# First feed-forward: tiles 0 and 1 take six chunks of h1 each before either takes the last two, and VectorE makes the low words of panels 12 to 14 alone

## The chip, the cores and the metric

The kernel runs on the eight cores of one Trainium2 chip. Each core has a TensorE (PE in the profile; its weight loads are PEld), a VectorE (DVE), a ScalarE (ACT), a GpSimd (POOL) and a SyncE (SP), which here only issues DMAs. The metric is the device time of the slowest core in microseconds (us); less is better. The cores don't talk to each other.

## The reference, cut to what matters

Two transformer blocks follow each other over 512 tokens of width 1024. Only the middle of the first block is touched by the change:

```python
x  = x + concatenate([a, p], axis=-1) @ w_out
h2 = rms_norm(x, norm2_g)            # y = x * rsqrt(mean(x*x) + 1e-6) * g
x  = x + (silu(h2 @ w_gate) * (h2 @ w_up)) @ w_down
```

Here `a` is the attention's output, `p` that of the pooling, `w_gate` and `w_up` are 1024 x 2816, and `w_down` is 2816 x 1024. All is float32.

## The kernel before

Each core computes the last result for 64 tokens of its own, and for what these need a window of 194 tokens (`WIN`). Activations lie with features on the 128 partitions, in chunks of 128 features: x1 and h1 have eight chunks, 0 to 7. All weights come as one stream of panels, 1 MB each, 16 blocks of 128 x 128, which SyncE loads in order into a ring of three slots in the first block.

To keep float32's precision, each weight of the first block is split into a high and a low word (`w_hi`, `w_lo`), and so is each activation. ScalarE writes the high words of a panel in two pieces (`high_part`, 1152 and 896 columns). The low words are the panel less its high words, by subtraction: VectorE does the first 1152 columns (`low_first`, line 1428 in `low_words`), and the other 896 are done by GpSimd (`low_part`, line 549) or by VectorE (`low_rest`), as the list `BY_VECTOR` says. Before, VectorE does both from panel 15 on, GpSimd the 896 columns of all earlier panels. The split words have three places (`PARTS`), so panel i + 3 is split when the tile that uses panel i last is done; `PREP` lists at which tile that is, and `prepare` does it.

TensorE's step is `split_step`: a matmul of the block's high word with both words of a chunk (388 columns, line 624), and one of its low word with the chunk's high word (194 columns, line 625). The two are called a pair in the text. The stages at hand are out1 (eight tiles, m = 0 to 7, the projection by `w_out`), ffn1 (22 tiles, each with a gate half and an up half, in two PSUM banks) and down1.

While out1 runs, VectorE and ScalarE go through a loop over m = 0 to 8. VectorE adds tile m to x (`residual`: line 1609 adds the PSUM bank and x, line 1611 adds the half that ScalarE copied to `low`, and signals `taken`); then it makes the low word of h1's chunk m - 1 (line 1460, signals `h_lo`) and adds that chunk's square to `sum_sq` (line 1411); then it prepares a panel, after m = 1, 3, 5 and 7 (panels 11, 12, 13 and 14). ScalarE does the high words beside it. h1 isn't yet divided by its root mean square: the sum of squares goes through a matmul on TensorE (`norm_stat`, line 659), a root on ScalarE (line 1102) and a reciprocal on VectorE (line 1423), and the factor is applied to the result of ffn1 (line 1636).

In ffn1, tile f uses panel 12 + f. Its 16 pairs are the two halves of eight chunks; chunks 0 to 5 of both halves come first, then chunks 6 and 7. Tile 0 waits for each chunk by `h_lo`, and the statistic stands behind tile 0. A tile opens when its two banks are free (`open_tile`): there are four such banks, tile 0 has banks 2 and 3, tile 1 has 0 and 1, tile 2 has 2 and 3 again. Tile 1 opens when VectorE has taken the last tile of out1; tile 2 opens when VectorE has taken tile 0 of ffn1, which is line 1634 and stands behind the reciprocal in VectorE's program. After that VectorE scales, subtracts panel 15 + f's low words around ScalarE's Silu, and writes the split product g1 (lines 1634 to 1644).

Of the kernel before, what the change touches and what calls it, by code (L numbers as in the profile page):

```python
# [32 lines left out]
KC = D // P  # L33
F = 2816
FC = F // P
OWN = T // CORES
HALO = 127 + 2 + 1
WIN = OWN + HALO
# [18 lines left out]
PER_PANEL = 16  # L57
PANEL = PER_PANEL * P
SLOTS = 3
PARTS = 3  # L60
# [10 lines left out]
def offsets(parts):  # L71

    first, at = {}, 0
    for name, n in parts:
        first[name] = at
        at += n
    return first, at
# [6 lines left out]
FIRST, BLOCKS = offsets([("k", 4 * KC), ("q", 4 * KC), ("v", 4 * KC), ("u", 4 * KC), ("out1", KC * KC),  # L84
                         ("ffn1", 2 * FC * KC), ("down1", FC * KC), ("k2", KC), ("v2", KC), ("q2", 4 * KC),
                         ("conv", 12 * KC), ("gate", 2 * KC * KC), ("mix", 8 * KC), ("out2", KC * KC),
                         ("ffn2", 2 * FC * KC), ("down2", FC * KC)])
PANELS = BLOCKS // PER_PANEL

TILE, TILES = offsets([("k", 4), ("q", 4), ("v", 4), ("u0", 1), ("heads0", 1), ("u1", 1), ("heads1", 1), ("u2", 1),  # L90
                   ("u3", 1), ("heads2", 1), ("pool", 4), ("heads3", 1), ("out1", KC), ("ffn1", FC), ("down1", KC), ("k2", 1),
                   ("v2", 1), ("q2", 1), ("conv", 3), ("gate", 4), ("branch0", 1), ("pv2", 1), ("branch1", 1), ("branch2", 1),
                   ("branch3", 1), ("out2", 1), ("ffn2", FC // 2), ("down2", 1)])
# [52 lines left out]
SPLIT1 = FIRST["k2"] // PER_PANEL  # L146
# [28 lines left out]
def places():  # L175


    bank, before, used, at = [], [], [-1] * BANKS, 0
    for n in range(TILES):
        if n in (TILE["q"], TILE["q"] + 1):  # L180

            bank.append(S_BANK + n - TILE["q"])
            before.append(-1)
            continue
        width = 2 if TILE["ffn1"] <= n < TILE["down1"] or n in (TILE["out2"], TILE["down2"]) else 1
        at += -at % width
        b = at % BANKS
        bank.append(b)
        before.append(max(used[b:b + width]))
        used[b:b + width] = [n] * width  # L190
        at += width
    return bank, before


BANK_OF, BEFORE = places()
# [21 lines left out]
TURN_AT, TURN_AT2 = 5, 4  # L217


BY_VECTOR = [*range(FIRST["ffn1"] // PER_PANEL + PARTS, SPLIT1)]  # L220
EVENTS = [("half", 0, -1), ("made", 0, 0)]
for _j in range(1, GROUPS_MIX):
    EVENTS += [(what, _j - (what == "turned"), ((_j - 1) * KC + k) // HEAD_STEPS)
# [19 lines left out]
def two_blocks(nc):  # L243
# [22 lines left out]
    def sb(name, shape, dt=F32, on=es):  # L266
        return on.enter_context(nc.sbuf_tensor(name, shape, dt))

    def sem(name):
        return es.enter_context(nc.semaphore(name))  # L270

    ps = es.enter_context(nc.psum_tensor("ps", [P, 8, 512], F32))
# [71 lines left out]
    h1s = sb("h1s", [P, KC, 2, WIN], F32R, on=feeding)  # L344
# [46 lines left out]
    mm_done, taken = sem("mm_done"), sem("taken")  # L391
# [8 lines left out]
    h_lo = sem("h_lo")  # L400
# [48 lines left out]
    def adds_before(norm):  # L449

        return (KC - 1) * NORMS.index(norm)
# [19 lines left out]
    with es, nc.Block() as block:  # L471
# [70 lines left out]
        def _(pool):  # L542
# [38 lines left out]
            for i in range(first_out + 1, SPLIT1):  # L581
                if i not in BY_VECTOR:
                    low_part(i)
# [7 lines left out]
        def _(pe):  # L591
# [7 lines left out]
            def open_tile(n):  # L599
                if BEFORE[n] >= 0:  # L600
                    pe.wait_ge(taken, BEFORE[n] + 1)
# [18 lines left out]
            def split_step(out, first, x, i, start, stop):  # L620

                slot, c = parts(first, i, True)
                n = x.shape[-1]
                pe.matmul(out[:, 0:2 * n], w_hi[:, slot, c], x, start=start, stop=False)  # L624
                return pe.matmul(out[:, 0:n], w_lo[:, slot, c], x[:, 0, :], start=False, stop=stop)  # L625
# [35 lines left out]
            def norm_stat(name, n, columns=()):  # L661
                pe.wait_ge(sq_added, adds_before(name) + KC - 1)
                stat(name, mean_all, sum_sq[:, 0:n], columns)
# [157 lines left out]
            for t, g in enumerate(GROUPS):  # L821
                n = TILE["pool"] + t
# [15 lines left out]
            made_by = {a: PV_TILE[a] for a in range(3)} | {4 + g: TILE["pool"] + t for t, g in enumerate(GROUPS)}  # L838
            made_by[3] = PV_TILE[3]
            split_tiles("out1", mix1, {i: (taken, n + 1) for i, n in made_by.items()}, list(made_by))  # L840
            for f in range(FC):
                n = TILE["ffn1"] + f
                open_tile(n)

                for e, i in [(e, i) for some in (range(KC - 2), range(KC - 2, KC)) for e in range(2) for i in some]:
                    if f == 0:
                        pe.wait_ge(h_lo, i + 1)
                    ins = split_step(ps[:, BANK_OF[n] + e, :], FIRST["ffn1"] + 2 * KC * f + e * KC, h1s[:, i, :, :], i,
                                     i == 0, i == KC - 1)
                ins.then_inc(mm_done, 1)  # L850
                if f == 0:
                    norm_stat("norm2", WIN)
            split_tiles("down1", g1, {i: (g_ready, i + 1) for i in range(FC)})


# [3 lines left out]
            for i, c in enumerate((slice(0, P), slice(P, WIN))):  # L859
                out = bank(TILE["v2"])[0:c.stop - c.start, i * P:(i + 1) * P]  # L860
                for k in range(KC):
                    ins = pe.matmul(out, h1[:, k, c], weight(FIRST["v2"] + k), start=k == 0, stop=k == KC - 1)
# [20 lines left out]
            def full_step(out, x, b, start, stop):  # L883

                return pe.matmul(out, x, weight(b, 4), start=start, stop=stop)  # L885
# [91 lines left out]
            n = TILE["pv2"]  # L977
            open_tile(n)
            for h in range(HEADS):
# [4 lines left out]
                ins = pe.matmul(out, v2[0:WIN - P, 1, c], pt2[0:WIN - P, h, 1, :], start=False, stop=True)  # L984
# [10 lines left out]
            n = TILE["out2"]  # L995
            open_tile(n)
            for i, (k, half) in enumerate(OUT2_STEPS):
                if k % 4 == 0:
                    pe.wait_ge(merged_ready, k // 4 + 1)
                ins = full_step(ps[0:F2, BANK_OF[n] + half, :], merged[:, k, :], FIRST["out2"] + 4 * i, k == 0, k == KC - 1)  # L1000
# [18 lines left out]
            n = TILE["down2"]  # L1019
# [9 lines left out]
            for f in range(FC):  # L1029
# [4 lines left out]
                for half in range(2):  # L1034
                    ins = full_step(half_of_output(half), g2[:, f, :], FIRST["down2"] + KC * f + 4 * half, False, f == FC - 1)
# [8 lines left out]
        def _(act):  # L1044
# [26 lines left out]
            def prepare(n, pieces=(0, 1)):  # L1071

                for i in PREP[n]:
                    for piece in pieces:
                        high_part(i, piece)
# [28 lines left out]
            def norm_root(name, out, e, columns=(), bank=STAT_BANK):  # L1104
                act.wait_ge(stat_done, STAT[name] + 1)
                for rows, c in columns:
                    root(rs_col[rows, c], ps[rows, TURN_BANK, c], e)
                root(out, ps[:, bank, 0:out.shape[-1]], e).then_inc(rooted, 1)
# [112 lines left out]
            for t, g in enumerate(GROUPS):  # L1221
                n = TILE["pool"] + t
# [10 lines left out]
            for m in range(KC + 1):  # L1233
                if m < KC:
                    second_half(TILE["out1"] + m)
                if m:
                    norm_chunk("norm2", TILE["out1"] + m - 1, m - 1, x1, h1s[:, m - 1, 0, :], h_hi)
                if m < KC:
                    prepare(TILE["out1"] + m)
            norm_root("norm2", rs[:, 0:WIN], 0)  # L1240
            for f in range(FC):
                second_half(TILE["ffn1"] + f)
# [15 lines left out]
            for i in range(2):  # L1258
                ins = act.activation(h1s2[:, i, :, 0, :], h1[:, 4 * i:4 * i + S, WIN - C2:WIN], ACT.Copy)
# [118 lines left out]
            n = TILE["down2"]  # L1378
# [7 lines left out]
        def _(dve):  # L1386
            class Steps:

                n = 0
# [28 lines left out]
            def factor(name, *roots):  # L1418

                s = STAT[name]  # L1420
                dve.wait_ge(rooted, s + 1)
                for r in roots:
                    ins = dve.reciprocal(r, r)
                ins.then_inc(factored, 1)
                dve.wait_ge(factored, s + 1)
# [9 lines left out]
            def low_rest(i):  # L1435

                if i - 1 not in BY_VECTOR:
                    dve.wait_ge(lo_rest, i)
# [3 lines left out]
            def low_part(i):  # L1442
                low_first(i)
                if i in BY_VECTOR:
                    low_rest(i)
# [7 lines left out]
            def prepare(n):  # L1453

                for i in PREP[n]:
                    low_part(i)
# [69 lines left out]
            for i in range(3):  # L1526
                n = KC * WPAD >> (i + 1)
# [49 lines left out]
            for u in range(UNITS + LAG):  # L1577
                if u < UNITS:
                    n = unit1(u)[2]
                    late = int(u >= EARLY)  # L1580
# [35 lines left out]
            for m in range(KC + 1):  # L1616
                if m < KC:
                    residual("out1", m, xw[:, m, PAD:PAD + WIN])
                if m:
                    dve.wait_ge(h_hi, m)  # L1620
                    normed_low(h1s[:, m - 1, 1, :], x1[:, m - 1, :], "norm2", m - 1, h1s[:, m - 1, 0, :])\
                        .then_inc(h_lo, 1)
                    add_square("norm2", WIN, m - 1)
                if m < KC:
                    prepare(TILE["out1"] + m)
            factor("norm2", rs[:, 0:WIN])
            for f in range(FC):
                n = TILE["ffn1"] + f
# [27 lines left out]
            for i in range(2):  # L1656
                ins = dve.tensor_tensor(h1s2[:, i, :, 1, :], h1[:, 4 * i:4 * i + S, WIN - C2:WIN], bits(h1s2[:, i, :, 0, :]),
                                        ALU.subtract)
# [74 lines left out]
            for h in range(HEADS):  # L1733
# [13 lines left out]
                i = slice(h % 4, h % 4 + 1)  # L1747
# [210 lines left out]
```

## Time and profile before

| what | value |
|---|---|
| three timed runs | 499.35, 500.58 and 500.60 us; median 500.58 |
| the profiled execution's own time | 500.42 us |
| span of its slowest core (6), first to last instruction | 498.1 us |
| spans of the eight cores | 492.6 to 498.1 us |
| busy share: PE, PEld, DVE, ACT, POOL | 93%, 68%, 63%, 54%, 10% |
| mean granted TensorE clock, core 6 | 0.987 of full speed |
| HBM read | 115.36 MB, 232 GB/s over the span |

The profile is of one execution, on its slowest core. The span leaves out what lies before the first and after the last instruction, 2.3 us here. The granted clock is given as a share of full speed: 1.00 is 2.4 GHz, 0.50 is 1.2 GHz. Between 300 and 390 us and between 405 and 485 us the DMA engines are busy nearly all the time.

### The profile page before, as it was taken

The numbers are of one execution on the slowest core, as the hardware profiler recorded it, in microseconds if no ns is written. First come the engines' busy times: TensorE is split into PE (matmuls) and PEld (weight loads), VectorE is DVE, ScalarE is ACT, GpSimd is POOL, SyncE is SP. The second block draws the span as 40 slices with busy tenths as digits, with TensorE's granted clock in tenths as the row PEclk, the third lists the DMA queues.
The fourth block names the chain that finished last, engine by engine and source line by source line (L and its number), as shares of the span: only waits on it lengthen the run. The fifth ranks groups of instructions, "written<-read, shape, count | busy, mean of one in ns | idle before, by whom it ended". The sixth has DMA issues, their size and how long they took to land.

```text
span 498.1 us, 6875 instructions; the slowest of 8 cores (492.6 to 498.1 us)
## 1 busy us (share of the span) xinstructions
PE 464.0 (93%) x2520; PEld 339.2 (68%) x2520; DVE 312.9 (63%) x612; ACT 267.0 (54%) x534; POOL 49.7 (10%) x42
## 2 busy tenths in 40 slices
PE   1997899996987999999999999999999999999993
PEld 1786666674987999999999999744443344444431
DVE  1588856587597888888874673566634256666310
ACT  2689632475476676676654554455341376555220
POOL 0313310067442000000000000000000000000000
PEclk9997999999998999999999999999999999999998
DMA  7985420332445656665675749999999469999992
GB/s 163 345 272 200 153 101 0 114 110 86 170 176 173 236 205 225 252 224 211 243 238 207 236 173 330 326 338 336 344 334 347 151 196 316 335 333 340 347 340 93
DMA packets 17959, 116.06 MB, mean 233 GB/s; under 512 B 2367, under 2 KB 2945, under 8 KB 4609
## 3 DMA queue, kind: packets, MB, share of 16 engines
q1 hardware_dynamic: 17927, 115.63, 68.6%
q8 instruction: 20, 0.33, 0.3%
q14 instruction: 12, 0.10, 0.1%
HBM read 115.36 MB, written 0.26 MB: 232 GB/s over the span
## 4 chain that ended last, share of the span: by engine, by line
PE 76%; DVE 7%; ACT 6%; DMA 6%; issue 3%; SPq 1%; DVEq 0%; ACTq 0%
PE ps L624 22%; PE ps L885 19%; PE ps L894 10%; PE ps L625 10%; PE ps L705 4%; DMA late_ring<-weights 3%; DMA ring<-weights 3%; ACT w_hi L1069 2%; PE ps L783 2%; PE ps L608 2%; DVE w_lo L1428 2%; DVE x L1611 1%; PE ps L806 1%; DVE sum_sq L1411 1%; PE ps L792 1%
## 5 line engine op out<-in xcount | busy, mean ns | idle before, releaser
L624 PE MATMUL ps<-h1s,w_hi 128*128 128x388 f32 x352 | 103.5, 366 | 4.7 <-DVE h1s L1460 4.7
L1428 DVE TENSOR_TENSOR w_lo<-ring,w_hi 128x896 fp32r<-128x896 f32 (+2 forms) x75 | 92.3, 1242 | 8.6 <-ACT w_hi L1069 8.5
L1069 ACT ACTIVATE w_hi<-ring 128x1152 fp32r<-128x1152 f32 (+1 forms) x90 | 92.1, 1045 | 3.8 <-DMA ring<-weights 3.8
L625 PE MATMUL ps<-h1s,w_lo 128*128 128x194 f32 x352 | 89.2, 253 | 0.0
L624 PEld LDWEIGHTS ps<-h1s,w_hi 128*128 128x128 f32 x352 | 67.0, 190 | 5.2 <-DVE h1s L1460 5.2
L625 PEld LDWEIGHTS ps<-h1s,w_lo 128*128 128x128 f32 x352 | 68.1, 194 | 0.0
L624 PE MATMUL ps<-g,w_hi 128*128 128x388 f32 x176 | 51.0, 362 | 0.0
L549 POOL TENSOR_TENSOR w_lo<-ring,w_hi 128x896 fp32r<-128x896 f32 x15 | 35.7, 2382 | 97.1 <-ACT w_hi L1069 96.9
L625 PE MATMUL ps<-g,w_lo 128*128 128x194 f32 x176 | 44.4, 252 | 0.0
L894 PE MATMUL ps<-w_hi,h2s 128*66 128x512 f32 x88 | 41.2, 490 | 0.0
L625 PEld LDWEIGHTS ps<-g,w_lo 128*128 128x128 f32 x176 | 33.6, 191 | 0.0
L1814 DVE SCALAR_TENSOR_TENSOR f_cv<-ps,vec,f_cv 128x64 f32<-128x64 f32 x88 | 17.9, 276 | 24.2 <-ACT f_cv L1346 24.2
L624 PEld LDWEIGHTS ps<-g,w_hi 128*128 128x128 f32 x176 | 33.1, 188 | 0.0
L678 PE MATMUL ps<-w_hi,hks 128*128 128x512 f32 x64 | 22.1, 420 | 10.4 <-DVE w_lo L1468 10.4
L1193 ACT ACTIVATE probs<-probs,neg_max 96x384 f32<-96x384 f32 (+2 forms) x24 | 13.6, 565 | 25.7 <-DVE neg_max L1556 25.6
L1150 ACT ACTIVATE low<-ps 128x194 f32<-128x194 f32 (+1 forms) x24 | 7.8, 330 | 35.4 <-PE ps L625 31.1
L885 PE MATMUL ps<-late_ring,h 128*66 128x512 f32 (+1 forms) x52 | 24.5, 593 | 0.0
L624 PE MATMUL ps<-hws,w_hi 128*128 128x388 f32 (+1 forms) x64 | 24.0, 427 | 0.0
L1346 ACT ACTIVATE f_cv<-ps,vec 128x64 f32<-128x64 f32 x44 | 10.2, 315 | 25.3 <-PE ps L931 25.3
L894 PE MATMUL ps<-w_hi,h1s 128*66 128x512 f32 (+1 forms) x56 | 23.6, 462 | 0.0
L705 PE MATMUL ps<-w_hi,hks 128*128 128x512 f32 x64 | 23.6, 417 | 0.0
L678 PEld LDWEIGHTS ps<-w_hi,hks 128*128 128x128 f32 x64 | 12.8, 200 | 13.9 <-DVE w_lo L1468 10.4
(218 smaller groups left out, 859.7 us busy)
## 6 DMA issues: line engine op xcount, KB each, us to landing
ring<-weights SPq DMA_DIRECT2D x65, 1024.0 KB, 6.6
late_ring<-weights SPq DMA_DIRECT2D x19, 1024.0 KB, 15.8
more_ring<-weights SPq DMA_DIRECT2D x12, 1024.0 KB, 15.0
last_slot<-weights SPq DMA_DIRECT2D x6, 1024.0 KB, 14.4
xk<-x_keys SPq DMA_DIRECT2D x3, 512.0 KB, 12.1
bias<-rel_bias SPq DMA_DIRECT2D x1, 1470.0 KB
bias_late<-rel_bias SPq DMA_DIRECT2D x1, 882.0 KB
xw<-x_window SPq DMA_DIRECT2D x1, 840.0 KB, 15.4
```

The source lines that it names most:

```text
L549: pool.tensor_tensor(w_lo[:, i % PARTS, c], slot(place(i)[0])[:, c], bits(w_hi[:, i % PARTS, c]), ALU.subtract).then_inc(lo_rest, 1)
L624: pe.matmul(out[:, 0:2 * n], w_hi[:, slot, c], x, start=start, stop=False)
L625: return pe.matmul(out[:, 0:n], w_lo[:, slot, c], x[:, 0, :], start=False, stop=stop)
L678: ins = pe.matmul(bank(TILE["k"] + i), hks[:, k, e, t], w[:, slot, c], start=k == 0 and j == 0, stop=k == KC - 1 and j == 2)
L705: ins = pe.matmul(bank(n), hks[:, k, e, t], w[:, slot, c], start=k == 0 and j == 0, stop=k == KC - 1 and j == 2)
L885: return pe.matmul(out, x, weight(b, 4), start=start, stop=stop)
L894: ins = pe.matmul(out, x, w[:, n % W2, c], start=start and j == 0, stop=False)
L1069: act.activation(w_hi[:, i % PARTS, c], slot(place(i)[0])[:, c], ACT.Copy).then_inc(hi_done, 1)
L1193: act.activation(p, p, ACT.Exp, scale=-1.0, bias=neg_max[0:n, u % 4:u % 4 + 1], accum_out=exp_sum[0:n, u % 4:u % 4 + 1]).then_inc(done, 1)
L1346: act.activation(f_cv[:, g % 2, j, :], ps[:, S_BANK + g % 2, j * F2 + 2:j * F2 + 2 + OWN], ACT.Copy, scale=col("fconv", 4 * FC + j % 2 * F ...
L1428: return dve.tensor_tensor(w_lo[:, i % PARTS, c], slot(place(i)[0])[:, c], bits(w_hi[:, i % PARTS, c]), ALU.subtract)
L1814: dve.scalar_tensor_tensor(o, x, col("fconv", 2 * FC * tap + j % 2 * FC + 2 * g + j // 2), o, ALU.mult, ALU.add).then_inc(conv2_done, 1)
```

## The change

Three things are altered. TensorE takes chunks 0 to 5 of tile 0, then chunks 0 to 5 of tile 1, then the last two chunks of tile 0, the statistic, and the last two chunks of tile 1; the other tiles are as before. `BY_VECTOR` begins three panels earlier, so the 896 columns of panels 12, 13 and 14 go from GpSimd to VectorE. And panel 14 is prepared one turn of the loop later on ScalarE and VectorE: behind chunk 7 instead of ahead of it.

```diff
-BY_VECTOR = [*range(FIRST["ffn1"] // PER_PANEL + PARTS, SPLIT1)]
+BY_VECTOR = [*range(FIRST["ffn1"] // PER_PANEL, SPLIT1)]
...
-            for f in range(FC):
+            def hidden_steps(f, chunks):
                 n = TILE["ffn1"] + f
-                open_tile(n)
-
-                for e, i in [(e, i) for some in (range(KC - 2), range(KC - 2, KC)) for e in range(2) for i in some]:
-                    if f == 0:
-                        pe.wait_ge(h_lo, i + 1)
-                    ins = split_step(ps[:, BANK_OF[n] + e, :], FIRST["ffn1"] + 2 * KC * f + e * KC, h1s[:, i, :, :], i,
-                                     i == 0, i == KC - 1)
-                ins.then_inc(mm_done, 1)
-                if f == 0:
-                    norm_stat("norm2", WIN)
+                if chunks[0] == 0:
+                    open_tile(n)
+                for e in range(2):
+                    for i in chunks:
+                        if f == 0:
+                            pe.wait_ge(h_lo, i + 1)
+                        ins = split_step(ps[:, BANK_OF[n] + e, :], FIRST["ffn1"] + 2 * KC * f + e * KC, h1s[:, i, :, :], i,
+                                         i == 0, i == KC - 1)
+                if chunks[-1] == KC - 1:
+                    ins.then_inc(mm_done, 1)
+
+
+            early, late = [*range(KC - 2)], [KC - 2, KC - 1]
+            hidden_steps(0, early)
+            hidden_steps(1, early)
+            hidden_steps(0, late)
+            norm_stat("norm2", WIN)
+            hidden_steps(1, late)
+            for f in range(2, FC):
+                hidden_steps(f, early + late)
...
-                if m < KC:
+                if m < KC - 1:
                     prepare(TILE["out1"] + m)
+            prepare(TILE["out1"] + KC - 1)
             norm_root("norm2", rs[:, 0:WIN], 0)
...
-                if m < KC:
+                if m < KC - 1:
                     prepare(TILE["out1"] + m)
+            prepare(TILE["out1"] + KC - 1)
             factor("norm2", rs[:, 0:WIN])
```

The lines of the changed program lie ten lines further on for ScalarE (1069 becomes 1079) and eleven or twelve for VectorE (1428 becomes 1439, 1609 becomes 1620, 1634 becomes 1646).

First place: VectorE around panel 13, ahead of chunk 5's low words. `w_lo` are the panel's low words, `x` is x1, `h1s` the split h1. Before:

```order
L1411 TENSOR_TENSOR sum_sq<-sum_sq,sq 128x194
L1428 TENSOR_TENSOR w_lo<-ring,w_hi 128x1152
L1609 TENSOR_TENSOR x<-ps,xw 128x194
L1611 TENSOR_TENSOR x<-x,low 128x194
L1460 SCALAR_TENSOR_TENSOR h1s<-x,vec,h1s 128x194
```

and in the changed program:

```order
L1422 TENSOR_TENSOR sum_sq<-sum_sq,sq 128x194
L1439 TENSOR_TENSOR w_lo<-ring,w_hi 128x1152
L1439 TENSOR_TENSOR w_lo<-ring,w_hi 128x896
L1620 TENSOR_TENSOR x<-ps,xw 128x194
L1622 TENSOR_TENSOR x<-x,low 128x194
```

The subtraction of 896 columns stands between; at panel 12 it is the same.

Second place: VectorE from tile 7 of out1 to the reciprocal, where panel 14 is made. Before:

```order
L1609 TENSOR_TENSOR x<-ps,xw 128x194
L1611 TENSOR_TENSOR x<-x,low 128x194
L1460 SCALAR_TENSOR_TENSOR h1s<-x,vec,h1s 128x194
L1411 TENSOR_TENSOR sum_sq<-sum_sq,sq 128x194
L1428 TENSOR_TENSOR w_lo<-ring,w_hi 128x1152
L1460 SCALAR_TENSOR_TENSOR h1s<-x,vec,h1s 128x194
L1411 TENSOR_TENSOR sum_sq<-sum_sq,sq 128x194
L1423 RECIPROCAL rs<-rs 128x194
```

and in the changed program:

```order
L1471 SCALAR_TENSOR_TENSOR h1s<-x,vec,h1s 128x194
L1422 TENSOR_TENSOR sum_sq<-sum_sq,sq 128x194
L1439 TENSOR_TENSOR w_lo<-ring,w_hi 128x1152
L1439 TENSOR_TENSOR w_lo<-ring,w_hi 128x896
L1434 RECIPROCAL rs<-rs 128x194
L1646 TENSOR_TENSOR f_in<-ps,low 128x388
```

Chunk 7's low words and square now stand ahead of the panel, and the panel has both its pieces there; behind them come the reciprocal and the addition of tile 0 of ffn1.

Third place: TensorE around the statistic, with the semaphores that each matmul waits for. Before, the last pair of tile 0, the statistic and the first pair of tile 1:

```order
L624 MATMUL ps<-h1s,w_hi 128x388 [waits h_lo]
L625 MATMUL ps<-h1s,w_lo 128x194
L659 MATMUL ps<-sum_sq,mats 128x194 [waits rooted,sq_added]
L624 MATMUL ps<-h1s,w_hi 128x388 [waits lo_first,taken]
L625 MATMUL ps<-h1s,w_lo 128x194
```

and in the changed program, from the same last pair of tile 0 to the first of tile 2:

```order
L624 MATMUL ps<-h1s,w_hi 128x388 [waits h_lo]
L625 MATMUL ps<-h1s,w_lo 128x194
L659 MATMUL ps<-sum_sq,mats 128x194 [waits rooted,sq_added]
L624 MATMUL ps<-h1s,w_hi 128x388
L625 MATMUL ps<-h1s,w_lo 128x194
...
L624 MATMUL ps<-h1s,w_hi 128x388 [waits lo_first,taken]
L625 MATMUL ps<-h1s,w_lo 128x194
```

Behind the statistic there are now four pairs of tile 1 (three are left out at the dots), and then tile 2 with its wait for `taken`; before there were the 16 pairs of tile 1. Tile 1's other 12 pairs, with their wait for `taken`, stand ahead of tile 0's last four.

## Rows read from the trace of the kernel before

**Rows 1.** Waits of TensorE, 120 to 180 us: us in total, times, longest.

```profile
PE ps L624 <- DVE h1s L1460: 4.7, 2, 2.5
```

**Rows 2.** Timeline of TensorE, tile 0 to tile 2: start, length, instruction, idle before.

```profile
147.51 0.45 PE L624 MATMUL ps<-h1s,w_hi 128*128 128x388 f32 x1 [2.17 <-DVE h1s L1460]
...
147.89 0.36 PE L624 MATMUL ps<-h1s,w_hi 128*128 128x388 f32 x1
...
149.62 0.36 PE L624 MATMUL ps<-h1s,w_hi 128*128 128x388 f32 x1
...
152.59 0.44 PE L624 MATMUL ps<-h1s,w_hi 128*128 128x388 f32 x1 [2.52 <-DVE h1s L1460]
...
153.54 0.82 PE L659 MATMUL ps<-sum_sq,mats 128*128 128x194 f32 x2
...
160.08 0.37 PE L624 MATMUL ps<-h1s,w_hi 128*128 128x388 f32 x1
```

**Rows 3.** Timeline of VectorE, panel 12 to tile 2 of ffn1.

```profile
137.90 1.36 DVE L1428 TENSOR_TENSOR w_lo<-ring,w_hi 128x1152 fp32r<-128x1152 f32 x1
...
142.49 0.36 DVE L1611 TENSOR_TENSOR x<-x,low 128x194 f32<-128x194 f32 x1
142.89 0.42 DVE L1460 SCALAR_TENSOR_TENSOR h1s<-x,vec,h1s 128x194 fp32r<-128x194 f32 x1
...
143.50 1.35 DVE L1428 TENSOR_TENSOR w_lo<-ring,w_hi 128x1152 fp32r<-128x1152 f32 x1
144.76 0.35 DVE L1609 TENSOR_TENSOR x<-ps,xw 128x194 f32<-128x194 f32 x1
145.15 1.85 DVE L1611 TENSOR_TENSOR x<-x,low 128x194 f32<-128x194 f32 x1
147.04 0.42 DVE L1460 SCALAR_TENSOR_TENSOR h1s<-x,vec,h1s 128x194 fp32r<-128x194 f32 x1
...
150.31 2.23 DVE L1460 SCALAR_TENSOR_TENSOR h1s<-x,vec,h1s 128x194 fp32r<-128x194 f32 x1
...
156.25 0.56 DVE L1634 TENSOR_TENSOR f_in<-ps,low 128x388 f32<-128x388 f32 x1
...
158.88 1.09 DVE L1428 TENSOR_TENSOR w_lo<-ring,w_hi 128x896 fp32r<-128x896 f32 x1
...
165.48 0.56 DVE L1634 TENSOR_TENSOR f_in<-ps,low 128x388 f32<-128x388 f32 x1 [0.63 <-PE ps L625]
```

**Rows 4.** Timeline of GpSimd, panels 13 and 14.

```profile
144.19 2.60 POOL L549 TENSOR_TENSOR w_lo<-ring,w_hi 128x896 fp32r<-128x896 f32 x1 [2.94 <-ACT w_hi L1069]
149.73 2.58 POOL L549 TENSOR_TENSOR w_lo<-ring,w_hi 128x896 fp32r<-128x896 f32 x1 [2.95 <-ACT w_hi L1069]
```

**Rows 5.** Timeline of ScalarE: panel 13's high words, and the root.

```profile
142.12 1.99 ACT L1069 ACTIVATE w_hi<-ring 128x1152 fp32r<-128x1152 f32 x2
...
154.40 0.42 ACT L1102 ACTIVATE rs<-ps,eps 128x194 f32<-128x194 f32 x1 [2.84 <-PE ps L659]
```

**Rows 6.** Timeline of TensorE: the next statistic, and what follows it.

```profile
306.45 0.57 PE L659 MATMUL ps<-sum_sq,mats 128*128 128x194 f32 x2
306.86 1.39 PE L862 MATMUL ps<-ring,h 128*128 128x128 f32 x11
```

**Rows 7.** Windows, core 6, then core 0: us, TensorE busy, granted clock, DMA share, GB/s.

```profile
155.00:156.00 1.00, 1.00 (x5) 0.50 0.87 254
...
148.00:150.00 2.00, 2.00 (x10) 0.61 0.89 262
```

**Rows 8.** Timeline of TensorE on core 2, waits ahead of out1.

```profile
117.65 0.44 PE L792 MATMUL ps<-mats,probs 98*128 98x98 f32 x3 [0.59 <-ACT pt L1201]
...
121.69 0.57 PE L826 MATMUL ps<-pool_d,w_pool 128*128 128x194 f32 x2 [1.54 <-DVE mix L1460]
```

**Rows 9.** Waits of TensorE, 160 to 500 us, longest first.

```profile
PE ps L885 <- DMA ring<-weights: 1.3, 2, 1.0
```

**Rows 10.** Waits of the queue that loads weights, 160 to 300 us.

```profile
SPq L495 <- DVE w_lo L1428: 132.3, 30, 7.3
```

## The prediction

> **What bounds the kernel now.** I read the waits of TensorE first, then its timeline around the longest, then the timelines of the two engines that it waits for. TensorE is busy 93% of the span, so only the few places count where it stands still. In the stretch from 120 to 180 us the largest entry is 4.7 us in two waits for VectorE's low words of h1 [rows 1]. The timeline puts both into the first feed-forward tile: 2.17 us idle ahead of 147.51, for chunk 5, and 2.52 us ahead of 152.59, for chunk 7 [rows 2].
>
> Why VectorE is late there is seen in its own rows. The addition of L1611 takes 0.36 us at 142.49, but 1.85 us at 145.15; the chunk's low words at L1460 take 0.42 us at 142.89, but 2.23 us at 150.31 [rows 3]. Each slow one lies over a low-word subtraction of GpSimd and ends just after it: GpSimd runs from 144.19 to 146.79 and from 149.73 to 152.31, the slow ones end at 147.00 and 152.54 [rows 4]. The addition of L1609 at 144.76, 0.35 us, reads one operand from PSUM; it runs within GpSimd's span at its usual length. So GpSimd's pieces of panels 12, 13 and 14 hold up VectorE by some 1.5 to 1.8 us each. The Trainium skill, "SBUF — State Buffer", section "Who interferes with whom", says that a VectorE instruction with two SBUF inputs and a GpSimd instruction that reads SBUF exclude each other for a whole instruction. The rows agree: the one that starts second ends 0.2 us after the first.
>
> There is a second loss behind the waits. From 152.59 to 160.08, where tile 2 begins, TensorE does 19 pairs of matmuls and the statistic [rows 2]. A pair takes (149.62 - 147.89) / 6 = 0.288 us [rows 2], and the statistic with the slot behind it 0.41 us (306.45 to 306.86) [rows 6], so 5.9 us would do; it takes 7.49. The missing 1.6 us is the clock: the granted clock is 0.50 from 155 to 156, which is 1.2 GHz [rows 7].
>
> **The change on VectorE.** Up to 137.90, panel 12's first subtraction, nothing differs. From there I add starts. The subtraction over 1152 columns holds the engine 1.26 us (143.50 to 144.76) [rows 3]. Behind it now comes the one over 896 columns, which GpSimd did before. The loop of the tiles has that very instruction at 158.88, 1.09 us long; as the longer one's next start comes 0.09 us before its end, I take 1.0. A chunk without a panel costs 0.39 (144.76 to 145.15), 0.40 (142.49 to 142.89) and 0.61 (142.89 to 143.50), together 1.40, once GpSimd is out of the way [rows 3]. Then chunk 4's L1609 starts at 137.90 + 1.26 + 1.0 = 140.16, chunk 5's at 141.56, panel 13's subtractions at 142.96 and 144.22, chunk 6's L1609 at 145.22, and the low words of chunk 5 at 145.22 + 0.79 = 146.01 instead of 147.04. So two blockings of 1.5 us go, two pieces of 1.0 come, and 1.0 us is gained. ScalarE's high words are there in time: its two pieces of a panel take 1.99 us [rows 5] and start after the square of chunk 4, near 141.6.
>
> Panel 14 is moved behind chunk 7, on ScalarE and on VectorE. Chunk 6's low words then start at 147.4 and chunk 7's at 148.0, done by 148.45, where they were done at 152.54 before. Panel 14's words follow: ScalarE's first piece ends near 149.2, VectorE's two subtractions at 150.5 and 151.5. Tile 2 is the first that wants them, after 156 us by the sum below, so the move costs nothing; if it did, each microsecond past that would stand on the path. Panel 14 comes free for the next load at 151.5 against 152.3 before, panels 12 and 13 a microsecond earlier too, so the stream of weights isn't later at any of the three.
>
> **The change on TensorE.** Tile 0 starts as before, and its pair for chunk 5 goes out 1.0 us earlier, at 147.51 - 1.03 = 146.48. Nothing stands in its way for 23 pairs: 7 of tile 0, 12 of tile 1, 4 of tile 0 (chunk 7 is ready since 148.45, and the bank of tile 1 was freed by chunk 7's addition at 147.4). With 0.09 us for the restart (147.51 to 147.89 less a pair) the statistic goes out at 146.48 + 0.09 + 23 x 0.288 = 153.19. Tile 1's last four pairs end at 153.19 + 0.41 + 1.15 = 154.75.
>
> **The wait that takes its place.** Tile 2 writes the banks of tile 0, and these are free only when VectorE has added tile 0's two parts at L1634; by its program order that stands behind the reciprocal, the reciprocal behind ScalarE's root, and the root behind the statistic. Before, tile 1's 16 pairs lay between statistic and tile 2 and covered this; now only four do. The statistic is 0.57 us long at full clock [rows 6] and ends at 153.76. ScalarE's root follows by 0.04 (153.54 + 0.82 to 154.40) [rows 2, 5]. From the root's start to the end of L1634 it took 156.25 + 0.56 - 154.40 = 2.41 us [rows 3, 5]. So the bank is free at 153.80 + 2.41 = 156.21, and tile 2 starts at 156.26 (0.05 as from 147.46 to 147.51), where TensorE has idled 1.5 us. With the restart of 0.09 this is 156.35 against 160.08: 3.7 us gained. In full: both old waits and the half clock go, 2.3 + 0.1, 2.6 + 0.1 and 1.6 counted from slot to slot, 6.7 together; what is left of the first wait, 1.4, and the new one, 1.6, come back.
>
> Tile 3 needs tile 1 added. VectorE's next tile runs L1634 of tile 1 after about 4.0 us of its own work, by 160.2, and tile 3 opens at 156.35 + 4.61 = 160.96, so no second wait follows. From then on a tile is 16 x 0.288 = 4.61 us on TensorE, and VectorE idled 0.63 of it [rows 3], so it catches up.
>
> **Whether the gain reaches the end.** After 160 us TensorE's longest waits are for weights, 1.3 us in two [rows 9]. The queue that loads them waits for VectorE's subtractions 30 times between 160 and 300 us, 132.3 us in all [rows 10]: the loads follow the engines, and start earlier when these do. The other cores lose the same at this place, so I carry the 3.7 us through whole: 500.42 - 3.7 = 496.7 us. The profiled execution lies within the three shown runs, 0.16 under their median of 500.58; 0.3%, 1.5 us, is about what a measurement of this kernel can tell from no change.
>
> **Rivals.** (1) The clock falls again. On core 0 one wait of 2.18 us was enough: the clock there is 0.61 of full speed over 148 to 150 us, before the second wait [rows 7]. Core 2 had 1.54 us idle ahead of 121.69, after waits of 0.59, and kept full clock [rows 8]. The new waits are 1.2 and 1.5 us, 8 us apart, and nearer to the second. A fall would cost what it cost before, 1.6 us, whether in the 23 pairs or behind tile 2: 498.3 us. Both waits with a fall: 499.9.
>
> (2) GpSimd isn't what slows VectorE, and the long additions stay long. Then the two pieces of 1.0 us come on top: chunk 5 at 149.5, the statistic at 156.2, tile 2 at 159.3, a gain of 0.7: 499.7 us. Against it speak the slow instructions, four of four, of which two are shown, that end with GpSimd's [rows 3, 4].
>
> (3) The weights set the end: the late loads run at the memory's pace, and an earlier TensorE waits for them. That gives 500.4. For it speaks that loads fill the DMA engines after 300 us; against it that their start follows the engines, and that TensorE waits so little there [rows 9].
>
> (4) Slower: VectorE becomes the bound of the tile loop. Tiles 0 and 1 now end 1.6 us apart instead of 6, so it enters tile 2 some 2 to 3 us late, and is also the engine with least slack. Its work is 4.61 - 0.63 = 3.98 us for each tile [rows 3]. It would have to reach 4.87 over the 20 tiles left to eat 3.7 us and 1.5 more; at 5.0 the time would be 496.7 + 20 x 0.39 = 504.5 us. Nothing in the rows asks for that: the loop's instructions are the same, and GpSimd is silent in it.
>
> **How the numbers follow.** Forecast as worked out, 0.62; one fall of the clock on the slowest core, 0.23; two falls, 0.03; (2) 0.04; (3) 0.05; (4) 0.03. The first two are faster by over 0.3%: 0.85. Two falls, (2) and (3) are within it: 0.12. Slower 0.03. The likeliest case's own range is 495.6 to 497.6: the new wait rests on a chain of five steps, each known to about 0.1 us, the two inserted pieces lie between 0.9 and 1.1 us each, and the runs shown spread over 1.25 us. For 8 in 10 the upper end has to take in one fall of the clock: 495.4 to 498.9.
>
> **What would show it.** In the profile after: L1611's additions of chunks 4 and 6 at 0.36 us and no GpSimd subtraction behind panel 11's; one wait for h1's low words of 1.2 us instead of two; a new wait of about 1.5 us ahead of tile 2, released by the addition of f_in; 12.5 us from the first pair of tile 0 to the first of tile 2, where it was 16.3; the granted clock at 1.00 throughout. It would be wrong if the slow instructions stayed, if the clock showed 0.50 between 146 and 160, if tile 3 or 4 waited for f_in too, or if the stage ended 3.7 us earlier and the span didn't.

## The result, and the profile after

The changed kernel took 497.36 us (median of 9 runs; 500.60 for the kernel before, 9 runs beside it). The ratio is 0.9929, with a 95% interval of 0.9906 to 0.9952: 0.5 to 0.9% faster, where 496.7 us was forecast, 0.7% below the profiled 500.42. The profiled execution is that of 497.36 us; its span on the slowest core, now core 5, is 495.5 us. Some executions take longer because the chip grants the cores of one die, or of both, a lower clock over long stretches: the ratios leave them out, and where a kernel has no others, only lengths on cores with full clock are given.

The gain is seen best in the stage itself, which hardly scatters. Two lengths are used from here on: the *opening*, from the first pair of ffn1's tile 0 to the first of its tile 2, and the *stage*, from the same pair to the first of down1. Both are differences of starts in TensorE's timeline, read on each core.

| kernel | opening, us, cores 0 to 7 | stage, us, cores 0 to 7 | from the stage's end to the core's last instruction |
|---|---|---|---|
| before | 16.31 to 16.37 | 108.57 to 108.63 | 243.3 to 245.8 |
| after | 12.47 to 12.51 | 104.83 to 104.86 | 243.2 to 244.7 |

So the opening is 3.85 us shorter and the stage 3.75, on every core (forecast: 3.7), and what follows takes as long as before: nothing is given back. The waits of TensorE in the changed kernel, 120 to 180 us (us in total, times, longest), answer to [rows 1]:

```profile
PE ps L624 <- DVE f_in L1646: 1.4, 1, 1.4
...
PE ps L624 <- DVE h1s L1471: 1.2, 1, 1.2
```

Two waits of 2.17 and 2.52 us have become one of 1.2, and a new one has come ahead of tile 2, for the addition that frees its banks. TensorE's timeline, as in [rows 2] (the first line is the first pair of tile 0, the last the first of down1; 0.36 to 0.47 us are the lengths):

```profile
145.97 0.36 PE L624 MATMUL ps<-h1s,w_hi 128*128 128x388 f32 x1
...
148.73 0.44 PE L624 MATMUL ps<-h1s,w_hi 128*128 128x388 f32 x1 [1.16 <-DVE h1s L1471]
...
155.45 0.51 PE L659 MATMUL ps<-sum_sq,mats 128*128 128x194 f32 x2
155.67 0.47 PE L624 MATMUL ps<-h1s,w_hi 128*128 128x388 f32 x1
...
158.48 0.44 PE L624 MATMUL ps<-h1s,w_hi 128*128 128x388 f32 x1 [1.38 <-DVE f_in L1646]
...
250.83 0.36 PE L624 MATMUL ps<-g,w_hi 128*128 128x388 f32 x1
```

From 148.73 to 155.45 there is no idle time: 23 pairs in 6.72 us. VectorE's timeline, to be held against [rows 3]:

```profile
136.01 1.90 DVE L1622 TENSOR_TENSOR x<-x,low 128x194 f32<-128x194 f32 x1
...
140.13 2.36 DVE L1439 TENSOR_TENSOR w_lo<-ring,w_hi 128x1152 fp32r<-128x1152 f32 x2
...
142.80 0.36 DVE L1622 TENSOR_TENSOR x<-x,low 128x194 f32<-128x194 f32 x1
...
145.20 2.36 DVE L1439 TENSOR_TENSOR w_lo<-ring,w_hi 128x1152 fp32r<-128x1152 f32 x2
147.47 0.36 DVE L1620 TENSOR_TENSOR x<-ps,xw 128x194 f32<-128x194 f32 x1
147.86 0.36 DVE L1622 TENSOR_TENSOR x<-x,low 128x194 f32<-128x194 f32 x1
148.26 0.42 DVE L1471 SCALAR_TENSOR_TENSOR h1s<-x,vec,h1s 128x194 fp32r<-128x194 f32 x1
...
150.26 0.42 DVE L1471 SCALAR_TENSOR_TENSOR h1s<-x,vec,h1s 128x194 fp32r<-128x194 f32 x1
...
151.46 2.36 DVE L1439 TENSOR_TENSOR w_lo<-ring,w_hi 128x1152 fp32r<-128x1152 f32 x2 [0.52 <-ACT w_hi L1079]
156.46 1.37 DVE L1434 RECIPROCAL rs<-rs 128x194 f32<-128x194 f32 x1 [2.64 <-ACT rs L1112]
157.86 0.56 DVE L1646 TENSOR_TENSOR f_in<-ps,low 128x388 f32<-128x388 f32 x1
```

A panel's two subtractions now stand together (x2, 2.36 us); the additions of x and low behind them take 0.36 us where they took 1.85, and chunk 7's low words take 0.42 where they took 2.23. GpSimd's last subtraction is panel 11's, so it has no row against [rows 4]:

```profile
135.24 2.46 POOL L549 TENSOR_TENSOR w_lo<-ring,w_hi 128x896 fp32r<-128x896 f32 x1 [7.29 <-ACT w_hi L1079]
```

Beside it one slow addition is left, 1.90 us at 136.01, as the change doesn't touch panel 11; no run gives VectorE that piece too. The granted clock, against [rows 7], is full over both waits (the columns are us, busy TensorE, weight loads, VectorE, ScalarE, GpSimd, clock, DMA share, GB/s):

```profile
145.00:157.00 12.00, 10.84 (x74) 10.46 (x73) 8.70 (x17) 7.47 (x15) 0.00 (x0) 1.00 0.54 201
157.00:163.00 6.00, 4.62 (x33) 4.52 (x32) 5.90 (x10) 5.23 (x8) 0.00 (x0) 1.00 0.26 79
```

In this execution it is full there on all eight cores, where before it fell on all eight.

### The profile page after: what moved, and what is told of

Read it like the earlier page. It is cut to its first block, busy times and chain, and to the rows that moved or that the text cites. A ratio compares the mean times of both kernels' runs of the same rounds, so it can differ in the third digit from the quotient of the medians.

```text
span 495.5 us, 6875 instructions; the slowest of 8 cores (488.6 to 495.5 us)
## 1 busy us (share of the span) xinstructions
PE 466.1 (94%) x2520; PEld 341.0 (69%) x2520; DVE 311.3 (63%) x615; ACT 267.7 (54%) x534; POOL 42.0 (8%) x39
## 4 chain that ended last, share of the span: by engine, by line
PE 79%; ACT 6%; DMA 6%; DVE 5%; issue 2%; SPq 1%; DVEq 0%; ACTq 0%
PE ps L624 24%; PE ps L895 19%; PE ps L625 10%; PE ps L904 10%; PE ps L705 5%; DMA late_ring<-weights 3%; DMA ring<-weights 3%; PE ps L783 2%; ACT w_hi L1079 2%; PE ps L608 2%; DVE w_lo L1439 1%; PE ps L806 1%; DVE sum_sq L1422 1%; SPq L503 1%; PE ps L792 1%
## 5 line engine op out<-in xcount | busy, mean ns | idle before, releaser
L624 PE MATMUL ps<-h1s,w_hi 128*128 128x388 f32 x352 | 102.1, 362 | 2.5 <-DVE f_in L1646 1.4
L1439 DVE TENSOR_TENSOR w_lo<-ring,w_hi 128x1152 fp32r<-128x1152 f32 (+1 forms) x78 | 95.4, 1237 | 7.3 <-ACT w_hi L1079 7.1
L549 POOL TENSOR_TENSOR w_lo<-ring,w_hi 128x896 fp32r<-128x896 f32 x12 | 28.0, 2338 | 90.2 <-ACT w_hi L1079 90.0
```

The source lines that it names most:

```text
L549: pool.tensor_tensor(w_lo[:, i % PARTS, c], slot(place(i)[0])[:, c], bits(w_hi[:, i % PARTS, c]), ALU.subtract).then_inc(lo_rest, 1)
L1439: return dve.tensor_tensor(w_lo[:, i % PARTS, c], slot(place(i)[0])[:, c], bits(w_hi[:, i % PARTS, c]), ALU.subtract)
```

## The experiments

Theory A is the prediction's: GpSimd's reads hold VectorE up, VectorE's low words hold TensorE up, and with these gone tile 2 waits for its banks. The rivals are written with each run.

**The list alone.** The kernel before, with one line changed:

```diff
-BY_VECTOR = [*range(FIRST["ffn1"] // PER_PANEL + PARTS, SPLIT1)]
+BY_VECTOR = [*range(FIRST["ffn1"] // PER_PANEL, SPLIT1)]
```

> The kernel before with only the list changed: VectorE makes all low words of panels 12 to 14, TensorE's order and panel 14's place as before. The opening (first pair of ffn1's tile 0 to the first of tile 2) was 16.3 us before and is 12.5 with the whole change. Theory A (GpSimd's pieces hold VectorE up for 1.5 to 1.8 us each, more than the 1.0 us that VectorE needs for them): the long additions fall to 0.36 us, the two waits are 1.2 and 1.9 us, the opening is 13.0 us at full clock and up to 14.6 where the clock falls; 0.3 to 0.7% faster than before. Theory B (VectorE has too much to do there, and the new order of TensorE brings the whole gain): the second wait grows, since VectorE has three more subtractions ahead of chunk 7; the opening is 16.3 us or more, and the time not below that of before.

Measured: 496.97 us against 500.21, ratio 0.9943 (0.9922 to 0.9964). The opening is 12.89 to 12.93 us on seven cores; on core 5 the clock fell, and it is 14.50. The two waits of core 0, in one row:

```profile
PE ps L624 <- DVE h1s L1460: 2.9, 2, 1.7
```

Theory A holds, theory B falls: VectorE has three instructions more, and is earlier. On the seven cores with full clock the list by itself brings 3.4 of the 3.85 us.

**TensorE's order alone.** The changed kernel without the other two parts: the list begins at panel 15 again, and panel 14 is prepared ahead of chunk 7.

```diff
-BY_VECTOR = [*range(FIRST["ffn1"] // PER_PANEL, SPLIT1)]
+BY_VECTOR = [*range(FIRST["ffn1"] // PER_PANEL + PARTS, SPLIT1)]
...
-                if m < KC - 1:
+                if m < KC:
                     prepare(TILE["out1"] + m)
-            prepare(TILE["out1"] + KC - 1)
```

> The kernel before with only TensorE's order changed: six chunks of tiles 0 and 1 ahead of the last two of each; GpSimd keeps its pieces, panel 14 its place. Theory A: the wait for chunk 5 stays at 2.2 us, that for chunk 7 is covered by tile 1's 12 pairs, and the wait ahead of tile 2 is 1.5 us; opening 13.6 us at full clock, up to 15.2 on cores where the clock falls after the first wait; 0.2 to 0.6% faster than before. Theory B: 12.5 us as with the whole change, and the same time as that.

Measured: 499.26 us against 500.21, ratio 0.9970 (0.9955 to 0.9986). Opening 13.51 to 13.53 us on seven cores, 15.12 on core 6, the slowest, where the clock fell. Core 0's waits:

```profile
PE ps L624 <- DVE h1s L1470: 2.2, 1, 2.2
PE ps L624 <- DVE f_in L1644: 1.4, 1, 1.4
```

The first wait is untouched, the second is gone, and the one ahead of tile 2 is there: as theory A has it. The parts don't add up: 3.4 and 2.8 us alone, 3.85 together. Both take away the fall of the clock (1.6 us), and both take from the wait for chunk 7: the list 0.8 of its 2.5 us, the order all of it. These 2.4 us can be had only once.

**Panel 14 not moved.** The changed kernel with the second half of the diff above, which stands in ScalarE's and in VectorE's loop.

> The changed kernel with panel 14 prepared ahead of chunk 7 again, as before. Theory A: chunk 7's low words come 2.3 us later, still 1.3 us ahead of the moment at which TensorE asks for them behind tile 1's 12 pairs; opening 12.5 us, the same time as the changed kernel. Rival: the move is what takes the second wait away; a wait for chunk 7 of 1 us or more comes back, opening 13.5 us or more.

Measured: 495.62 us against 500.21, ratio 0.9910 (0.9888 to 0.9931); opening 12.47 to 12.52, stage 104.82 to 104.88 us. That is the changed kernel to 0.03 us, and the intervals of the two ratios overlap. The waits of core 5 are the changed kernel's too:

```profile
PE ps L624 <- DVE f_in L1644: 1.4, 1, 1.4
PE ps L624 <- DVE h1s L1470: 1.2, 1, 1.2
```

The move costs nothing and brings nothing: tile 1's 12 pairs cover panel 14's words either way.

**The banks of tile 0 freed first.** The changed kernel with ScalarE's copy of tile 0 ahead of the root, and VectorE's addition ahead of the reciprocal:

```diff
+            second_half(TILE["ffn1"])
             norm_root("norm2", rs[:, 0:WIN], 0)
...
-            factor("norm2", rs[:, 0:WIN])
             for f in range(FC):
...
                 dve.wait_ge(taken, n + 1)
+                if f == 0:
+                    factor("norm2", rs[:, 0:WIN])
                 dve.tensor_tensor(x, x, both(rs[:, 0:WIN], 2), ALU.mult).then_inc(f_scaled, 1)
```

> The changed kernel with tile 0 taken out of PSUM ahead of the root mean square: ScalarE copies tile 0's half ahead of the root, and VectorE adds it ahead of the reciprocal. Theory A (tile 2 waits for its banks, held by the chain statistic, root, reciprocal, addition): the wait of 1.4 us ahead of tile 2 goes, opening 11.0 us, 1.5 us less than the changed kernel, about 495.9 us. Rival: tile 2 waits for something else that ends at the same time (panel 14's words, VectorE's backlog): opening stays at 12.5 us, or another wait of a microsecond shows up at tile 2 or 3.

Measured: 497.52 us against 500.21, ratio 0.9930 (0.9906 to 0.9955): no gain over the changed kernel is seen, where theory A had 495.9. The opening is 10.93 to 10.96 us, as theory A has it: tile 2 did wait for its banks. But the stage is 105.1 us on seven cores, 0.3 more than with the change (106.7 on core 6, where the clock fell behind the last wait): a wait shows up at tile 3, as in the rival's second half. Core 7's waits, 140 to 165 us:

```profile
PE ps L624 <- DVE f_in L1647: 1.7, 1, 1.7
PE ps L624 <- DVE h1s L1473: 1.2, 1, 1.2
```

The wait for f_in now stands ahead of tile 3. The larger part of its reason is in ScalarE's timeline:

```profile
150.15 0.50 ACT L1158 ACTIVATE low<-ps 128x388 f32<-128x388 f32 x1 [3.39 <-PE ps L625]
150.67 1.28 ACT L1112 ACT_TABLE_LOAD   x1
151.96 0.42 ACT L1112 ACTIVATE rs<-ps,eps 128x194 f32<-128x194 f32 x1
```

and in VectorE's:

```profile
150.75 0.56 DVE L1647 TENSOR_TENSOR f_in<-ps,low 128x388 f32<-128x388 f32 x1 [2.44 <-ACT low L1158]
152.49 1.37 DVE L1436 RECIPROCAL rs<-rs 128x194 f32<-128x194 f32 x1 [1.17 <-ACT rs L1112]
...
157.28 0.55 DVE L1647 TENSOR_TENSOR f_in<-ps,low 128x388 f32<-128x388 f32 x1
```

In the changed kernel the load of the Sqrt table lay in ScalarE's idle time, long before the root at 156.00:

```profile
152.29 1.28 ACT L1112 ACT_TABLE_LOAD   x1
```

It stands directly ahead of the root in ScalarE's order, so with the copy put in front it is on the path. VectorE waits 1.17 us for the root, and all that follows, tile 1's addition at 157.28 too, is that much later. By these rows some 0.5 us of the 1.66 us at tile 3 would be left without it (an estimate): the reciprocal now stands between the two additions as well. The Trainium skill, "ScalarE: Activation LUTs", section "What ACT_TABLE_LOAD costs", gives 1283 ns for the load and with a drain some 2.66 us for a switch. The load agrees; the whole is 1.31 us here, from the end of the copy at 150.65 to the root at 151.96, and the measurement decides.

**Both banks freed first.** As the last run, with three more edits: a Sqrt of one element ahead of the copy, ScalarE's copy of tile 1 behind the root, and VectorE's addition of tile 1 behind the reciprocal.

```diff
+            act.activation(y_sq[:, 1:2], eps[:, 1:2], ACT.Sqrt)
             second_half(TILE["ffn1"])
             norm_root("norm2", rs[:, 0:WIN], 0)
+            second_half(TILE["ffn1"] + 1)
...
+                if f == 0:
+                    take_hidden(0)
+                    factor("norm2", rs[:, 0:WIN])
+                    take_hidden(1)
+                elif f > 1:
+                    take_hidden(f)
```

Here take_hidden is the addition of line 1646 with its waits.

> The changed kernel with tiles 0 and 1 both taken out of PSUM first (tile 0 ahead of the reciprocal, tile 1 right behind it), and a one-element Sqrt on ScalarE ahead of tile 0's copy, so that the load of the Sqrt table lies in idle time again. Theory A (in the run that freed tile 0's banks first the gain went into a table load of 1.28 us that had lost its cover, and into tile 1's addition, which stood behind all of VectorE's work on tile 0): no wait at tile 2 or 3, opening 10.95 us, from tile 0 to down1 103.3 to 103.8 us, 1.0 to 1.5 us less than the changed kernel. Rival (VectorE has the work of two tiles to do there, in whatever order, and is the bound): the wait moves on to tile 4, and the stage stays at 104.8 us or more.

Measured: opening 10.93 to 10.96 and stage 103.54 to 103.57 us on the six cores whose clock was full throughout the stage. No wait is left at tile 2, 3 or 4, and the rival falls: VectorE can carry both tiles. What the covered table load brings and what the earlier addition brings, this run doesn't separate. No total is given for this kernel and the next three.

**Everything moved.** The last kernel, with panel 13 prepared one turn later too:

```diff
-                if m < KC - 1:
-                    prepare(TILE["out1"] + m)
-            prepare(TILE["out1"] + KC - 1)
+                prepare(TILE["out1"] + (m if m < 5 else m - 1))
```

> As the run with both banks freed first, and panel 13 is also prepared one turn of the loop later, behind chunk 5's low words instead of ahead of them. Theory A: chunk 5's low words are done 2.3 us earlier and the first wait of 1.15 us goes; what is left is a wait of up to 0.3 us where tile 1 opens. Opening 9.8 to 10.0 us, from tile 0 to down1 102.2 to 102.8 us, 2 to 2.6 us less than the changed kernel. Rival as for the run with both banks freed first: the stage does not come below that run's by more than 0.3 us, because VectorE's backlog takes it back at tile 4 or 5.

Measured: opening 9.86 to 9.88, stage 102.46 to 102.48 us on the four cores whose clock was full throughout the stage (0, 1, 4 and 5). That is 1.1 us below the last kernel: the first wait is gone as well.

**GpSimd busy again, reading.** The changed kernel with a subtraction on GpSimd that nobody uses:

```diff
+            for n, i in enumerate(BY_VECTOR[:3]):
+                pool.wait_ge(hi_done, 2 * i + 2)
+                for j in range(1):
+                    pool.tensor_tensor(sq[:, :, WIN:T], halves(slot(place(i)[0])[:, c]), halves(bits(w_hi[:, i % PARTS, c])), ALU.subtract).then_inc(extra, 1)
+                    pool.wait_ge(extra, 1 * n + j + 1)
```

The next load of the slot and the next high words also wait for it (these lines are left out here).

> The changed kernel, in which GpSimd does a subtraction of no use at panels 12, 13 and 14: 636 columns out of the panel and its high words into a corner of a buffer that nothing reads, started by the same high words as its pieces before. Theory A (VectorE's instructions with both operands in SBUF and GpSimd's reads exclude each other): VectorE's instructions near it are drawn out by 1 to 2 us again, chunk 5 is late by at least 1.5 us more, the first wait is 2.6 us or more. Rival (GpSimd is not what slows VectorE; the removed instructions on VectorE's path did): first wait 1.15 us, as in the changed kernel.

Measured on core 0, GpSimd, and then VectorE:

```profile
137.88 1.89 POOL L596 TENSOR_TENSOR sq<-ring,w_hi 128x636 f32<-128x636 f32 x1 [3.33 <-ACT w_hi L1095]
144.17 1.98 POOL L596 TENSOR_TENSOR sq<-ring,w_hi 128x636 f32<-128x636 f32 x1 [4.40 <-ACT w_hi L1095]
```

```profile
136.99 3.73 DVE L1455 TENSOR_TENSOR w_lo<-ring,w_hi 128x1152 fp32r<-128x1152 f32 x2
...
143.42 3.68 DVE L1455 TENSOR_TENSOR w_lo<-ring,w_hi 128x1152 fp32r<-128x1152 f32 x2
```

VectorE's two subtractions take 3.7 us instead of 2.36, twice. The piece of 1152 columns, under way when GpSimd starts, keeps its 1.36 us; the one of 896 columns behind it takes 2.4 instead of 1.09, and ends 0.95 us after GpSimd's. VectorE waits for nothing between 136.99 and 150 us, so the added waits of loads and high words have no part in this. Chunk 5 is 2.6 us later, and the first wait is 3.8 us:

```profile
PE ps L638 <- DVE h1s L1487: 3.8, 1, 3.8
```

**GpSimd busy, only writing.** The same place, with four fills of 636 columns instead:

```diff
+                for j in range(4):
+                    pool.memset(sq[:, :, WIN:T], 0.0).then_inc(extra, 1)
+                    pool.wait_ge(extra, 4 * n + j + 1)
```

> The same, but GpSimd fills the same 636 columns with zeros four times at each of the three panels: it is busy there, writes SBUF, and reads nothing. Theory A: VectorE's instructions keep their length (0.36 us for the addition of x and low), first wait 1.15 us, opening 12.5 us. Rival (any work of GpSimd slows VectorE): as with the subtraction of no use, VectorE's instructions are drawn out, and the first wait grows by what GpSimd's fills take.

Measured on core 0, GpSimd, and then VectorE (the first line is panel 11's subtraction, which is in both kernels):

```profile
130.31 2.46 POOL L551 TENSOR_TENSOR w_lo<-ring,w_hi 128x896 fp32r<-128x896 f32 x1 [5.53 <-ACT w_hi L1091]
136.08 2.69 POOL L594 MEMSET sq<- 128x636 f32 x4 [3.31 <-ACT w_hi L1091]
```

```profile
131.09 1.91 DVE L1634 TENSOR_TENSOR x<-x,low 128x194 f32<-128x194 f32 x1
...
135.21 2.36 DVE L1451 TENSOR_TENSOR w_lo<-ring,w_hi 128x1152 fp32r<-128x1152 f32 x2
137.88 0.36 DVE L1634 TENSOR_TENSOR x<-x,low 128x194 f32<-128x194 f32 x1
```

Under GpSimd's fills, 2.69 us long, VectorE's instructions keep their 2.36 and 0.36 us; under its subtraction, earlier in the same trace, the addition takes 1.91. The first wait is 1.2 us and the opening 12.51, as in the changed kernel. So it is GpSimd's reading that counts. The Trainium skill, "SBUF — State Buffer", section "Who interferes with whom", says just this: a VectorE instruction with two SBUF inputs contends with a GpSimd instruction that reads SBUF, not with one that only writes it. Both runs agree (1.91 and 0.36 us).

**The times again.** The kernel with everything moved, beside the changed one:

> The kernel of the run with everything moved once more, for its time: in the first call every kernel, the kernel before too, ran on a disturbed chip and its totals say nothing. On the cores that were not disturbed the stage from tile 0 to down1 was 102.5 us against 104.85 with the change and 108.6 before. Theory A: what the stage gains reaches the end, so 6.1 us or 1.2% less than before, about 494.4 us. Rival (the weights' stream sets the end): no more than the change itself gives, about 497 us.

> The changed kernel beside it, on the same chip: 0.7% less than before, about 497 us, and 2.4 us more than the kernel with everything moved. Rival: the same time as that kernel.

Cores 0 to 3 were granted a clock of 0.85 to 0.88, so the totals (548.13 and 549.09 us) don't decide. On cores 4 to 7 the stage is 102.47 to 102.50 and 104.84 to 104.86 us, and from its end to the last instruction 244.7 to 245.4 and 245.3 to 245.6 us: in that one execution of each the 2.4 us reach the end. A third time, on another chip:

> The kernel with everything moved a third time, on another chip, since the second call's totals were disturbed even more. On the undisturbed die of that call the cores' spans were 490.2 to 493.4 us, against 493.2 to 494.1 for the changed kernel. Theory A: the stage's gain of 6.1 us reaches the end, 1.0 to 1.3% less than before. Rival (the weights' stream takes it back): 0.7% less than before, as with the change alone.

> The kernel with both banks freed first, beside it on the same chip: stage from tile 0 to down1 103.55 us, 5.0 us less than before, so 0.9 to 1.0% less in time by theory A, and 1.1 us more than the kernel with everything moved; the same time as that by the rival.

All cores there were granted 0.89 to 0.95, and all kernels took over 520 us. Under that clock: everything moved, ratio 0.9901 (0.9872 to 0.9929); both banks first, 0.9925 (0.9888 to 0.9963). Both are faster than before. Whether the first beats the changed kernel in total time stays open: its interval holds theory A's 0.987 to 0.990 and ends at the change's own 0.9929. In the stage it is shown, 2.4 us. Everything moved against both banks first is 103.56 against 104.80 and 104.81 us in the stage on cores 0 and 1, whose clock there was 0.98 to 0.99: 1.2 us apart, where 1.1 was expected.

## Why the prediction was right, point by point

Times in the changed kernel are given from the first pair of tile 0; the forecast's are taken from 143.75, that pair's start in the profile before.

- **GpSimd holds VectorE up: shown.** Of the four slow instructions the three beside panels 12, 13 and 14 became quick, and the one beside panel 11, which GpSimd still does, kept its 1.90 us. Bringing GpSimd's reads back gave 3.8 us of wait, and writes in their place 1.2.
- **The first wait.** Forecast 1.2 us, measured 1.14 to 1.16. The price of 1.0 us for a piece of 896 columns was right: the two together take 2.28 us from start to start (140.13 to 142.41), where 2.26 was added.
- **Chunk 7 in time.** Forecast done at 4.70, measured 150.68 - 145.97 = 4.71; the statistic goes out at 9.48 instead of 9.44.
- **The new wait ahead of tile 2.** Forecast 1.5 us, measured 1.38, by the chain that was named: root, reciprocal, addition. That addition ends at 158.42 and tile 2's first pair starts at 158.48. The run that freed tile 0's banks first shows that the banks are what it waits for: freed earlier, the wait goes. That the table load has to stay covered once the copy is put ahead of the root, and that tile 1's addition is next in line, the prediction did not see; neither had a part in the change itself.
- **Panel 14's move costs nothing: shown.** Nor does it bring anything.
- **The clock.** The likeliest case, given 0.62, had it stay full on the slowest core. It stayed full on all eight cores in the profiled execution of the changed kernel, and on all eight with panel 14 not moved, where the waits are the same; with waits of 1.15 and 1.71 us (the list alone) it fell on one of eight, with 2.19 and 1.38 (the order alone) on one of eight, and with 1.15 and 1.65 (tile 0's banks freed first) on one of eight. With what waits it would have fallen on the changed kernel too, no run shows. The fall cost 1.6 us each time, as in the sum (14.50 - 12.90, 15.12 - 13.53, and 106.72 - 105.14 in the last one's stage).
- **The gain reaches the end: shown for the stage.** What follows the stage takes 243.2 to 244.7 us against 243.3 to 245.8.
- **The total is 0.66 us above the forecast**, within the measurement: by the ratio's interval the gain is 2.4 to 4.7 us. That it came so near is in part luck: with panel 14 not moved, the same stage, the total was 495.62 (against 500.21). In the profiled execution the slowest core began the stage at 145.97, the latest of all cores, where they began between 140.45 and 145.97, and between 140.75 and 143.75 before. This scatter of the first 145 us is larger than the difference, and the change doesn't touch it.

What the forecast didn't say is where the gain comes from: it summed the whole change, and the list alone gives nine tenths of it in the opening at full clock (3.4 of 3.85 us).

## What to carry to other kernels

When two engines share work, look at what the helper's instructions do to the length of the other's: taking the help away made VectorE earlier here. Two edits that each remove the same wait don't add up, so time each alone. And when an order is changed to fill a wait, look for what the filled-in work had covered: the banks two tiles on, a reciprocal, a table load.

## What the runs showed of the hardware

An addition of VectorE with both operands in SBUF, 0.36 us long, takes 1.9 us when a GpSimd subtraction reads SBUF beside it, and 0.36 us beside four GpSimd fills of 2.69 us together. An addition with one operand in PSUM keeps its 0.35 us beside both (at 144.76 [rows 3], and at 137.49 in the run with fills). The instruction of VectorE that was under way when GpSimd's began kept its length (1.35 us at 143.50, 1.36 with the added subtraction); the one that came behind was drawn out. GpSimd pays too, but less: its piece of 896 columns takes 2.58 and 2.60 us beside such work of VectorE [rows 4], and 2.1 us from 123.32 on in the kernel before (two in 4.17 us), where VectorE reads PSUM.
